# A hybrid retention and HGRN2 layer on eight cores: the modulation columns from transposed weights, and x normalised on another engine

## The edit

The host now passes the shift and scale columns transposed (`w_mod`, 4096 x 2048) and the gate columns as an array of their own (`w_gate`). One block of w_mod is 128 features by 2048, 8 KB a row and 1 MB, in one transfer. cond is spread over the partitions once, by TensorE and ScalarE, to a 128 x 2048 tile, and VectorE computes a column of shift or scale by one `tensor_tensor_reduce` over the 2048 elements, with the bias as its start value. TensorE's part in the sums is gone. The blocks go round four buffers and three tiles of x that have been transposed. x is normalised by GpSimd with one multiply and add per tile, behind a small operation for its offset. The small inputs and cond come earlier, ScalarE waits per feature block instead of per pair, and TensorE takes the first unit in steps of one feature block, `first_forget(k)` and `early_values(k)`, which are the products of before in another order.

```diff
-ABUFS = 5
-SMALLS_AFTER = 5
+ABUFS = 4
+FREED_X = (5, 6, 7)
+BLOCKS = 2 * NK
+SMALLS_AFTER = 1
+COND_AFTER = 3
...
+def ada_buffers():
+
+    order, own = [], 0
+    for n in range(BLOCKS):
+        lap = n % (ABUFS + len(FREED_X))
+        dead = [i for i, t in enumerate(FREED_X) if n <= 2 * (2 * t) + 1]
+        if n < 21:
+            order.append(lap)
+        elif n in (25, 26):
+            order.append(ABUFS + n - 24)
+        else:
+            order.append(own % ABUFS)
+            own += 1
+        assert order[-1] < ABUFS or order[-1] - ABUFS in dead
+    return order
+
+
+ADA_BUF = ada_buffers()
+ADA_BEFORE = [max([m for m in range(n) if ADA_BUF[m] == ADA_BUF[n]], default=None) for n in range(BLOCKS)]
+ADA_LOADS = [1 + ADA_BUF[:n].count(ADA_BUF[n]) for n in range(BLOCKS)]
...
-    ada_in = [place(f"ada_in{i}", A0 + i * 8 * KB, [P, 4, 512])[0] for i in range(ABUFS)]
-    ada_sum = [[place(f"ada_sum{i}{j}", (A0 + ABUFS * 8 * KB, (NT * 8 - 4) * KB)[i] + j * 2 * KB, [P, 512])[0]
-                for j in range(2)] for i in range(2)]
-    smalls = place("smalls", A0 + ABUFS * 8 * KB + 4 * KB, [P, P])[0]
+    ada_in = [place(f"ada_in{i}", A0 + i * 8 * KB, [P, D])[0] for i in range(ABUFS)] + [x_in[t] for t in FREED_X]
+    cond_bc = place("cond_bc", A0 + ABUFS * 8 * KB, [P, D])[0]
+    smalls = place("smalls", A0 + (ABUFS + 1) * 8 * KB, [P, P])[0]
...
-        def ada(i):
-
-            if i >= ABUFS:
-                sp.wait_ge(ada_used, dve_products(i - ABUFS))
-                if i - ABUFS < PE_CHUNKS:
-                    sp.wait_ge(ada_pe_used, i - ABUFS + 1)
-            k, j = 4 * (i % 4), i // 4
-            cols = w_ada_k[:, k:k + 4, 0:2 * D].rearrange("p k (s n) -> p k s n", s=2)
-            for h in range(2):
-                sp.dma_start(ada_in[i % ABUFS][:, :, 256 * h:256 * h + 256],
-                             cols[:, :, h, 256 * j:256 * j + 256]).then_inc(ada_loaded[i % ABUFS], 16)
+        def ada(n):
+
+            if ADA_BEFORE[n] is not None:
+                sp.wait_ge(ada_used, ADA_BEFORE[n] + 1)
+            elif ADA_BUF[n] >= ABUFS:
+                sp.wait_ge(x_turned, 4 * (FREED_X[ADA_BUF[n] - ABUFS] + 1))
+            row = (n % 2) * D + n // 2 * P
+            sp.dma_start(ada_in[ADA_BUF[n]][:], w_mod[row:row + P, :]).then_inc(ada_loaded[ADA_BUF[n]], 16)
...
-            for i in range(4 * j, 4 * j + 4):
-                ada(i)
+            for n in range(4 * j, 4 * j + 2):
+                ada(n)
...
             if j == 0:
                 sp.dma_start(masks[:], masks_dram).then_inc(tables_in, 16)
             for step in RING_STEPS[2 * j:2 * j + 2]:
                 ring_load(step)
+            for n in range(4 * j + 2, 4 * j + 4):
+                ada(n)
...
-        def mod_product(i):
-
-            j, part = i // 4, i % 4
-            if i == 0:
-                pe.wait_ge(smalls_placed, 1)
-                pe.wait_ge(cond_ready, 1)
-            elif part == 0:
-                pe.wait_ge(mod_ready, j)
-            pe.wait_ge(ada_loaded[i % ABUFS], 32 * (i // ABUFS + 1))
-            k = 4 * part + 3
-            for c in range(4):
-                last = mm(aux[:, W + 4 * j + c:W + 4 * j + c + 1], ada_in[i % ABUFS][:, 3, c * P:(c + 1) * P],
-                          cond[:, k:k + 1], start=(i == 0 and c == 0), stop=False)
-            last.then_inc(ada_pe_used, 1)
-
-        def mod_sums(j):
-
-            pe.wait_ge(ada_used, dve_products(4 * j + 3))
-            if j:
-                pe.wait_ge(mod_ready, j)
-            for c in range(4):
-                for part in range(2):
-                    last = mm(aux[:, W + 4 * j + c:W + 4 * j + c + 1], ada_sum[j % 2][part][:, c * P:(c + 1) * P],
-                              ones[:, 0:1], start=False, stop=(part == 1))
-            last.then_inc(mod_done, 1)
+        def spread_cond():
+
+            pe.wait_ge(cond_ready, 1)
+            pe.wait_ge(smalls_placed, 1)
+            for b, bank in enumerate((own, sc0, sc1, aux)):
+                for j in range(4):
+                    last = mm(bank[:, j * P:(j + 1) * P], cond[:, 4 * b + j:4 * b + j + 1].to_broadcast([P, P]), ident[:],
+                              start=(j == 0), stop=True)
+                last.then_inc(cond_spread, 1)
 
         for t in range(NT):
             turn_x(t)
             if t == SMALLS_AFTER:
                 pe.wait_ge(smalls_in, 64)
                 nc.tensor.transpose(sc0[:, 0:P], smalls[:], ident[:]).then_inc(smalls_turned, 1)
-        for part in range(4):
-            mod_product(part)
-        mod_sums(0)
-        for part in range(2):
-            mod_product(4 + part)
+            if t == COND_AFTER:
...
+                spread_cond()
...
+        def first_forget(k):
+
+            step = ("all", 0, k // 2)
+            slot, _ = ring_slot(step)
+            wait_lo(pe, step)
+            if k == 0:
+                pe.wait_ge(x_placed, 4 * NT)
+            pe.wait_ge(h_ready, k + 1)
+            for b in range(4):
+                at = (k % 2) * W + b // 2 * P
+                for i, (wp, hp) in enumerate(PARTS):
+                    last = mm(main[:, b, :], w_part[wp][:, slot, at:at + P], h_part[hp][:, k, b % 2 * 512:(b % 2 + 1) * 512],
+                              start=(k == 0 and i == 0), stop=(k == NK - 1 and i == 2))
+                if k == NK - 1:
+                    last.then_inc(bank_done[b], 1)
+            if k % 2 and k < NK - 1:
+                last.then_inc(w_used, 1)
+
+        def early_values(k):
...
-        all_step(0, 0)
-        mod_sums(1)
-        early_step(0)
-        for kp in range(1, STEPS - 1):
-            all_step(0, kp)
-            mod_sums(kp + 1)
-            early_step(kp)
-        all_step(0, STEPS - 1)
-        early_step(STEPS - 1)
+        for k in range(NK):
+            first_forget(k)
+            early_values(k)
...
+            if t == COND_AFTER:
+                for b, bank in enumerate((own, sc0, sc1, aux)):
+                    act.wait_ge(cond_spread, b + 1)
+                    fn(cond_bc[:, b * 512:(b + 1) * 512], bank[:], ACT.Copy).then_inc(cond_placed, 1)
...
-            act.wait_ge(mod_ready, j + 1)
             for k in (2 * j, 2 * j + 1):
+                act.wait_ge(ada_used, 2 * k + 2)
...
-        def ada_add(i):
-            dve.wait_ge(ada_loaded[i % ABUFS], 32 * (i // ABUFS + 1))
-            if i % 4 == 0 and i >= 8:
-                dve.wait_ge(mod_done, i // 4 - 1)
-            first = dve_products(4 * (i // 4) - 1) if i >= 4 else 0
-            for kk in range(on_dve(i)):
-                w, c_k = ada_in[i % ABUFS][:, kk, :], cond[:, 4 * (i % 4) + kk:4 * (i % 4) + kk + 1]
-                no = (dve_products(i - 1) if i else 0) + kk
-                acc = ada_sum[(i // 4) % 2][(no - first) % 2][:]
-                if no - first < 2:
-                    ts(acc, w, c_k, None, ALU.mult).then_inc(ada_used, 1)
-                else:
-
-                    dve.wait_ge(ada_used, no - 1)
-                    stt(out=acc, in0=w, scalar=c_k, in1=acc, op0=ALU.mult, op1=ALU.add).then_inc(ada_used, 1)
+        def mod_column(n):
+
+            if n == 0:
+                dve.wait_ge(scale_bias, 1)
+                dve.wait_ge(cond_placed, 4)
+            dve.wait_ge(ada_loaded[ADA_BUF[n]], 16 * ADA_LOADS[n])
+            block, k = ada_in[ADA_BUF[n]][:], n // 2
+            to = (shift_t, scale1_t)[n % 2][:, k:k + 1]
+            nc.vector.tensor_tensor_reduce(out=block, in0=block, in1=cond_bc[:], scale=1.0,
+                                           scalar=ada_bias[:, n % 2 * NK + k:n % 2 * NK + k + 1], op0=ALU.mult, op1=ALU.add,
+                                           accum_out=to).then_inc(ada_used, 1)
...
-        def x_norm(t):
-            dve.wait_ge(x_rstd_ready, t + 1)
-            x_rows = x_in[t][:]
-            ts(x_rows, x_rows, stats[:, 2 * t:2 * t + 1], stats[:, 2 * t + 1:2 * t + 2], ALU.subtract,
-               ALU.mult).then_inc(x_normed, 1)
...
-        x_moments(0)
         for t in range(NT):
-            if t < NT - 1:
-                x_moments(t + 1)
-            x_norm(t)
-            if t == SMALLS_AFTER + 1:
+            x_moments(t)
+            if t == SMALLS_AFTER + 2:
                 make_cond()
-        for i in range(4):
-            ada_add(i)
-            if i == 0:
-                make_bounds()
+        make_bounds()
...
-        dve.wait_ge(x_turned, 4 * NT)
-        for j in range(1, NK // 2):
-            ada_add(4 * j)
-            mod_columns(j - 1)
-            for part in (1, 2):
-                ada_add(4 * j + part)
-                split_lo(RING_STEPS[2 * j - 3 + part:2 * j - 2 + part])
-                low_h(2 * j - 3 + part)
-            ada_add(4 * j + 3)
-        mod_columns(NK // 2 - 1)
-        split_lo(RING_STEPS[NK - 2:NK])
-        low_h(NK - 2)
+        for k in range(NK):
+            mod_column(2 * k)
+            if k:
+                low_h(k - 1)
+            mod_column(2 * k + 1)
+            if k % 2 == 0:
```

(52 more changed lines are left out.)

## What the kernel has to compute

```python
cond = jax.nn.silu(c)
mod = cond @ w_ada[l] + b_ada[l]                  # (2048) @ (2048, 6144)
shift, scale, gate = jnp.split(mod, 3, axis=-1)
h = (_layernorm_noaffine(x) * (1.0 + scale[:, None]) + shift[:, None]).astype(x.dtype)
proj = h @ w_in[l]
rq, rk, rv, rg, hq, hf, hi, hg = jnp.split(proj, SPLIT_POINTS, axis=-1)
...   # rotary and retention of 4 heads, HGRN2 of 8 heads, each gated
mixed = jnp.concatenate([ret, hgo], axis=-1).astype(x.dtype)
y = mixed @ w_out[l]
z = ALPHA * x + gate[:, None] * y
x = (_layernorm_noaffine(z) * ln_w[l] + ln_b[l]).astype(x.dtype)
```

## Where the time went without the edit

| | |
|---|---|
| time, median of 3 runs | 897.48 us (894.52 to 904.5) |
| the profiled execution: span of the slowest core | 891.7 us (cores 879.9 to 891.7 us) |
| TensorE matmuls busy | 821.0 us (92%) |
| VectorE busy | 558.7 us (63%) |
| ScalarE busy | 393.5 us (44%) |
| GpSimd busy | 174.8 us (20%) |
| bytes moved by DMA | 149.27 MB, mean 167 GB/s |

### Profiler output for the unedited kernel

The page is one execution under the profiler, slowest core; times in us unless marked ns, Lnnn a source line. Parts: engine busy times, 40 slices in busy tenths (PEclk is TensorE's granted clock), DMA queues, the critical chain, the costliest instruction groups (busy, mean ns, idle before and its releaser), DMA issues. The chain is left out here.

```text
span 891.7 us, 13601 instructions; the slowest of 8 cores (879.9 to 891.7 us)
## 1 busy us (share of the span) xinstructions
PE 821.0 (92%) x5345; PEld 746.1 (84%) x5345; DVE 558.7 (63%) x902; ACT 393.5 (44%) x656; POOL 174.8 (20%) x191
## 2 busy tenths in 40 slices
PE   2579789788999999999999999999999999999993
PEld 2578678787889998899988999999999888878872
DVE  5988887745843854435543355543738758784788
ACT  2633333447335531345312453225436646562781
POOL 0001011000600240002300024072501622330241
PEclk9959989899999999999999999999999999999997
DMA  9999999455545543534334353355458365552893
GB/s 282 311 283 300 287 273 282 129 148 153 144 112 142 143 119 90 147 114 133 109 83 130 107 136 113 96 142 154 107 136 248 111 196 166 158 157 71 240 327 118
DMA packets 129135, 149.27 MB, mean 167 GB/s; under 512 B 7960, under 2 KB 106608, under 8 KB 127664
## 3 DMA queue, kind: packets, MB, share of 16 engines
q1 hardware_dynamic: 128128, 146.99, 57.1%
q0 software_dynamic: 224, 1.31, 0.5%
q10 hardware_dynamic: 720, 0.10, 0.1%
HBM read 147.33 MB, written 1.05 MB: 166 GB/s over the span
## 5 line engine op out<-in xcount | busy, mean ns | idle before, releaser
L1596 DVE TENSOR_TENSOR w_low<-w_raw,w_high 128x512 fp32r<-128x512 f32 x229 | 167.2, 756 | 164.3 <-ACT w_high L1136 163.7
L1136 ACT ACTIVATE w_high<-w_raw 128x512 fp32r<-128x512 f32 x242 | 149.4, 629 | 271.2 <-DMA w_raw<-w_in 266.6
L706 PE MATMUL main<-w_high,h_hi 128*128 128x256 f32 x640 | 182.8, 286 | 1.5 <-DVE w_low L1596 1.5
L706 PE MATMUL main<-w_high,h_lo 128*128 128x256 f32 x640 | 181.1, 283 | 0.0
L706 PE MATMUL main<-w_low,h_hi 128*128 128x256 f32 x640 | 181.1, 283 | 0.0
L706 PEld LDWEIGHTS main<-w_high,h_hi 128*128 128x128 f32 x640 | 122.8, 192 | 2.0 <-DVE w_low L1596 2.0
L706 PEld LDWEIGHTS main<-w_low,h_hi 128*128 128x128 f32 x640 | 122.8, 192 | 0.0
L706 PEld LDWEIGHTS main<-w_high,h_lo 128*128 128x128 f32 x640 | 122.7, 192 | 0.0
L706 PE MATMUL main<-h_hi,w_high 128*128 128x512 f32 x256 | 105.4, 412 | 14.5 <-DVE h_lo L1613 14.2
L706 PE MATMUL main<-h_hi,w_low 128*128 128x512 f32 x256 | 102.5, 401 | 0.0
L706 PE MATMUL main<-h_lo,w_high 128*128 128x512 f32 x256 | 102.5, 401 | 0.0
(11 more groups left out here) (333 smaller groups left out, 1645.0 us busy)
## 6 DMA issues: line engine op xcount, KB each, us to landing
w_raw<-w_in SPq DMA_DIRECT2D x224, 256.0 KB, 4.0
ada_in<-w_ada SPq DMA_DIRECT2D x64, 512.0 KB, 9.5
w_raw<-w_ada SPq DMA_DIRECT2D x64, 256.0 KB, 3.5
ew_raw<-w_out SPq DMA_DIRECT2D x33, 256.0 KB, 8.1
x_in<-x SPq DMA_DIRECT2D x8, 1024.0 KB, 17.3
x_raw<-x SPq DMA_DIRECT2D x16, 448.0 KB, 4.4
w_raw<-w_out SPq DMA_DIRECT2D x18, 256.0 KB, 8.2
kx_raw<-w_out SPq DMA_DIRECT2D x6, 256.0 KB, 11.1
```

The source lines that it names most:

```text
L706: return nc.tensor.matmul(*a, skip_group_check=True, **k)
L1136: fn(high_of(step), raw_of(step), ACT.Copy).then_inc(w_hi_ready, 1)
L1596: tt(low_of(step), raw_of(step), high_of(step).bitcast(F32), ALU.subtract).then_inc(w_lo_ready["dve"], 1)
```

## Expected

DMA loads at 285 GB/s were taken to bound the first 185 us, with TensorE nearly always busy behind. Ending that stage about 18 us earlier, less some for TensorE's clock and a DMA rate short of 324, gave 879 us, range 868 to 893.

## On the chip

New time over old: 0.974, so faster.

The changed kernel takes 876.13 us (median of 4 runs, 872.96 to 876.86); the kernel before took 897.19 us beside it. The ratio is 0.974, 95% interval 0.970 to 0.979: 2.6% faster. The forecast was 879 us, range 868 to 893.

What follows compares the result with a forecast made beforehand.

Steps and rivals of the forecast that it cites:

- the stage's gain: First stage, making operand h: its end moves about 18 us earlier and the rest of the kernel shifts with it.
- the loss to TensorE's clock: After the first stage: some of the 18 us is lost to TensorE's clock; no separate size given.
- the loads alone set the stage's end: First stage: 37.8 MB take 122 us instead of 132, the last block landing near 153 us; VectorE stays under DMA time.
- the mix of long and short rows: First-stage loads: about 310 GB/s expected, against 285 before and 324 for the x load.
- The last h_lo: End of the first stage: last h_lo ends near 159 us, against 176.8 us before.
- The first h_lo: Start of the first stage's h blocks: first h_lo moves from 61 to near 50 us, ahead of TensorE's need.
- VectorE's price: First stage: a 2048-wide multiply and sum costs 2.3 to 2.6 us, so 32 cost 79 us.
- its slack: First stage: VectorE needs 6.5 us a column pair against 7.6 us of DMA, close but under it.
- The strongest other way: First stage: multiply and sum takes 4.5 us, stage ends near 215 us, kernel about 925 us; slower by over 1%: 0.07.
- The move of the normalisation of x: First stage: VectorE loses this work; GpSimd takes about 2.5 us a tile plus offset, below the 3.3 us tile arrival.

Runs made afterwards that it cites:

- the five edited kernels of the experiments: Kernel before with 8 KB rows (879.31 us); changed kernel with 1 KB rows 4 MB apart (929.9), near 1 KB rows (883.12), VectorE normalisation (871.62), half sums (866.02).
- second profiled execution: The changed kernel run again, unedited, beside the other runs: 876.78 us, ratio 0.977.

## Review

### Why the prediction was right in its time, and which of its steps missed

The time was right: 879 us forecast, 876.1 measured, faster by over 1% as forecast. Two of its sizes were off in opposite directions, the stage's gain (18 us forecast, 25 measured) and the loss to TensorE's clock (next to nothing forecast, about 8 us measured), so that it came within 3 us is in part luck. And one step, that the loads alone set the stage's end, was only half of what the changed kernel does.

**The main cause: the rate of the first stage's load.** In the first stage the operand h is made, block by block of 128 features; its low part, h_lo, is VectorE's last operation for a block. The stage ends when the early values are first read; on the mean of the eight cores that moved from 184.5 to 159.4 us, 25.1 us earlier. The prediction said that the DMA engines pace this stage at 285 GB/s, and that rows of 8 KB would raise the rate. Both held: in the kernel before VectorE waited 15 to 20 us for the chunks of shift and scale. With the kernel before left as it was and only these columns laid out in rows of 8 KB, the load ran at 320 GB/s, the stage ended 13.3 us earlier, and the kernel took 879.3 us beside 894.2. With the changed kernel and only the rows cut to 1 KB out of the same places, the load ran at 289 GB/s and the stage ended 13.5 us later than with long rows. So long rows are a little over half of the gain. Both edits also change the number of transfers (one for two), and row length and that number weren't separated.

**The rate was undersized.** The forecast took 310 GB/s for the mix of long and short rows, though the long rows of x had shown 324. Measured were 334 GB/s from 45 to 110 us and 313 from there to 150 us (core 6). The last h_lo was forecast to end at 159 us; it started at 154.8 us on core 5 and takes 1.22 us, so it ended at 156.0.

**The rest of the stage's gain.** On core 5 the stage's end moved by 24.2 us, from 184.2 to 160.0. They divide so: the first h_lo starts at 56.0 instead of 61.0 us (5.0); a feature block takes (154.8 - 56.0) / 15 = 6.59 us instead of (175.6 - 61.0) / 15 = 7.64 (15.8); and from the last h_lo to the first read it is 5.2 instead of 8.6 us (3.4). With rows of 1 KB in the changed kernel a block took (168.8 - 55.7) / 15 = 7.54 us (core 3), so 14.3 of the 15.8 go with the rows. With the normalisation back on VectorE the first h_lo of core 5 starts at 60.0 us, so that move is 4.0 of the 5.0. The 3.4 us at the end come with the new order, in which TensorE takes one block at a time; the prediction had counted 18 us at the stage's end by the last h_lo alone and left this term out. That the order gives these 3.4 us is read from the two traces and wasn't tried by itself.

**The first h_lo was placed too early.** The forecast was 50 us; it was 53 to 56 us. The blocks had landed (no sum before 115 us waited for one on core 6), but VectorE sat before the first sum for a small ScalarE result that stands behind all copies of x in ScalarE's order (changed kernel, core 6):

```profile
L1529 DVE TENSOR_TENSOR vecs<-vecs x1: 166/166/166, 43.4 to 43.4; 128x8 f32<-128x8 f32 x1
its engine sat idle before it (us, times) until:
  ACT vecs L1113: 8.4, 1
```

With each sum halved h_lo began at 49.4 to 52.9 us and the stage still ended at 159.5 us on the mean, against 159.4; so the later start cost at most about 1 us of the last h_lo (154.1 against 153.1 us).

**VectorE's price was right, its slack was not there.** A multiply and sum was put at 2.3 to 2.6 us and took 2.35 us, with 0.08 us to read the accumulator; VectorE's work for a feature block was put at 6.5 us, and the first h_lo and the last are (154.8 - 56.0) / 15 = 6.59 us a block apart. The prediction set that under 7.6 us of DMA a block and let the loads alone fix the end. But the loads run ahead into the seven buffers until the first sum starts, at 44.6 to 47.6 us, and from then on six of the eight cores never waited for a block (core 6, the longest, 4.1 us in all). From 45 to 110 us core 6 had VectorE busy 64.3 of 65 us and the load at 334 GB/s: both were full, and on most cores VectorE set the pace. Cutting each sum in half shows what stands right behind it: on core 2 VectorE's busy time fell from 63.5 to 41.8 of 65 us, it now waited 33.7 us for blocks, the load ran at 332 GB/s against 329, and the stage ended at 159.5 us on the mean, against 159.4. So the two limits end within about 1 us of each other: a faster VectorE alone gains nothing, and a slower or later one costs at once. The strongest other way, that a multiply and sum takes twice its width and undoes the gain, had its condition wrong: 2.35 us against the 4.5 it needed.

**The move of the normalisation of x was a small part, about 4 us.** GpSimd took 2.05 us a tile, forecast about 2.5, under the 3.3 us in which a tile arrives. With it back on VectorE the first h_lo started 4.5 us later on the mean of the cores (2.7 to 6.8) and the stage ended 4.2 us later (1.7 to 7.6).

**Part of the stage's gain was taken back by the clock.** The prediction passed the stage's gain on whole, less "some" for the clock, which its sum put at next to nothing (897.5 - 18 = 879.5). The passing on is borne out: from the stage's end to the core's end it was 701.8 us before on the mean of the eight cores, and 700.8 to 703.1 us in the five edited kernels of the experiments. In the changed kernel itself it was 702.9 us on the four cores of its second profiled execution that had no stretch at a granted clock of 0.81, but 710.5 us on the other four, and 710.5 us on the mean of the first, whose cores had 64 to 182 us each at that clock. The stretches cost about 8 us, then. In one execution two cores that read the same product at 182.4 and 182.2 us read a later one at 674.2 and 684.4 us: 10 us, with 91 us at 0.81 in between. Like is compared with like on the chip where both kernels ran several times: there the cores with a mean clock above 0.96 ended at 885.0 us on the mean before and 861.8 after, those below at 895.1 and 873.2. So the change is worth 22 to 23 us there, and the reported 21 us, on the first chip, is between slowest cores, of which the one after had such stretches and the one before, in its profile, had none. The forecast of 18 came near by a stage undersized by 7 us and a loss to the clock that had no size. The Trainium skill, "TensorE: Matmul & The Clock Gate", section "Seeing it yourself", describes a peak-current limiter that takes a whole die to 13/16 of the clock, 81%, when several of its cores run dense matmuls. The level in the traces, 0.81, agrees; the rest differs here: in one execution it took two cores of each die and left the other two, and in six of the eight profiles, with all eight cores at work, it took none.

### What to carry to other kernels

Where the DMA engines are full while a weight is streamed, look at the row length of the load before its engines' work: in this stage 1 KB rows ran at 279 to 291 GB/s and 8 KB rows at 317 to 334 on the eight cores, and a layout made once on the host moved the end of the stage by some 13 us. The same 1 KB rows laid 4 MB apart in memory were worse still: 219 GB/s. When a load gets faster and an engine beside it turns 99% busy, ask in both directions. Halve its work: if the end of the stage stays, the load is a limit too. Give it more, or start it later: if the end moves with it, it has no slack. Here both were so, and the next gain needs both.

### What the runs showed of the hardware that was not expected

A multiply and sum takes 2.35 us, but 3.35 to 3.39 us when it starts while GpSimd splits a weight, four times in the stage on core 6 (its 11 sums out of tiles of x and 21 out of the other buffers average 2534 and 2442 ns against medians of 2344 and 2347, 4.1 us in all). From the timeline of the changed kernel, core 6 (start and duration in us):

```profile
44.63 2.35 DVE L1548 CUSTOM_DVE_ANT_0 ada_in<-ada_in,cond_bc,smalls_t 128x2048 f32<-128x2048 f32 x1
46.02 2.08 POOL L2122 TENSOR_TENSOR w_low<-w_raw,w_high 128x512 fp32r<-128x512 f32 x1 [5.57 <-ACT w_high L1124]
46.90 0.08 DVE L1548 DVE_READ_ACCUMULATOR2_ANT vecs<- 128x1 f32 x1
46.90 3.35 DVE L1548 CUSTOM_DVE_ANT_0 ada_in<-ada_in,cond_bc,smalls_t 128x2048 f32<-128x2048 f32 x1
...
60.07 1.30 POOL L2122 TENSOR_TENSOR w_low<-w_raw,w_high 128x512 fp32r<-128x512 f32 x1 [11.97 <-ACT w_high L1124]
60.12 3.39 DVE L1548 CUSTOM_DVE_ANT_0 x_in<-x_in,cond_bc,smalls_t 128x2048 f32<-128x2048 f32 x1
```

The one that starts first keeps its time. The sum of 44.63 was under way when GpSimd began, and kept its 2.35 us, while the GpSimd operation took 2.08 us instead of 1.30; the sums of 46.90 and 60.12 began behind the GpSimd operation and lost 1.0 us each. The Trainium skill, "SBUF — State Buffer", section "Who interferes with whom", states that a VectorE instruction with two SBUF inputs contends with a GpSimd instruction that reads SBUF; both operations here are of those kinds, and the trace agrees: the sum that started second lost 1.0 us to an overlap of 1.2 to 1.3 us.
